# Indexer tiles between the first weighted inputs, and rotary pairs turned on VectorE, in a DMA-fed layer kernel

### What does this kernel compute?

```python
hn = rms_norm(x, norm_mix)                      # 256 tokens x 2048
qa, ka, va, qb, kb, vb, qi, ki, wi = split(hn @ w_in)
out_a = chunked_relpos_attention(rms(qa), rms(ka), va, rel_bias)        # 8 heads of 128
qb, kb = rope(rms(qb)), rope(rms(kb))           # first 32 of 128 values of a head turn in pairs
qi, ki = rope(qi), rope(ki)                     # indexer: 16 heads of 64, one key head of 64; 16 values turn
score = sum_h w_h * relu(qi_h . ki)             # top 64 admissible keys of each query
out_b = softmax(qb . kb over those keys) @ vb
h = x + concat(out_a, out_b) @ w_out
h = h + PEER(rms_norm(h))                       # query product, routing, 16 experts a head: gathered rows of u and v
h = h + sigmoid(rms_norm(h) @ w_gate) * (p @ w_proj)

def partial_rope(x, pos):                       # x1 = first half of the turned part, x2 = second half
    r1 = x1 * cos - x2 * sin
    r2 = x2 * cos + x1 * sin
```

### What was edited?

Key head 10 and its tile come ahead of indexer tiles 6 to 15. These ten tiles are used two at a time behind the first five of the eight chunk pairs of weighted_inputs(0), and the indexer's keys behind the last pair. The columns of the rotary weights are ordered on the host so that the two halves of a pair lie 32 partitions apart, and VectorE multiplies across them; the permutation matmuls are gone. Output tiles 6 and 7 are loaded to the memory of yt once value tile 7 is used, and the six places of later begin at value tile 14 (before: 13), so value tiles 13 and 10 go to the ring and output tiles 9 and 10 out of it.

```diff
-IDX_AFTER = {8: range(0, 6), 9: range(6, 16)}
+IDX_AFTER = {8: range(0, 6), 10: range(6, 16)}
-SPLIT = [*range(10), INDEX_KEYS, *range(10, NH)]
+SPLIT = [*range(11), INDEX_KEYS, *range(11, NH)]
...
+    TILES += [("idx", k) for k in IDX_AFTER.get(h, ())]
+    if h == 10:
+        TILES.append(("ki", 0))
     if h in (10, 11):
         TILES.append(("k", h + 1))
-    TILES += [("idx", k) for k in IDX_AFTER.get(h, ())]
-    if h == 9:
-        TILES.append(("ki", 0))
...
-BESIDE = [("v", t) for t in (12, 13, 10, 14, 11, 15)] + [("out", 8)] + LATE
+IN_YT = [("out", 6), ("out", 7)]
+IN_STAGE = [("v", 12)]
+IN_LATER = [("v", 14), ("v", 11), ("v", 15), ("out", 8), ("out", 9), ("out", 10)]
+BESIDE = IN_YT + IN_STAGE + IN_LATER + LATE
...
+                if (kind, k) == IN_YT[0]:
+                    sp.wait_ge(tile_used, used(("v", 7)))
-                if (kind, k) == ("v", 13):
+                if (kind, k) == IN_LATER[0]:
                     sp.wait_ge(part_used, PARTS * len(SPLIT))
...
+            high_parts(10)
             key_squares(9)
             softmax_exp(0)
             softmax_exp(1)
+            probs_evac(0, 2)
+            key_squares(10)
             high_parts(INDEX_KEYS)
-            high_parts(10)
+            y_evac(0)
+            high_parts(11)
             indexer_evac()
-            probs_evac(0, 2)
-            high_parts(11)
-            key_squares(10)
...
+            def turn_pairs(tmp, v, sin):
+                own[0] += 2
+                nc.vector.tensor_tensor(tmp[first], v[second], sin[second], ALU.mult).then_inc(dve_own, 1)
+                nc.vector.tensor_tensor(tmp[second], v[first], sin[first], ALU.mult).then_inc(dve_own, 1)
             def key_rope(h):
-                dve.wait_ge(kperm_mm, h - 7)
                 dve.wait_ge(k_evac, h + 1)
-                nc.vector.tensor_tensor(TMP[:, 0, :], ps[ROTBANK][:, 0:T], SIN[:, tab], ALU.mult).then_inc(dve_own, 1)
+                turn_pairs(TMP[:, 0, :], KT[:, h, :], SIN[:, tab])
...
+                    if m == 0:
+                        for k in IDX_AFTER[10][2 * pr:2 * pr + 2]:
+                            indexer(k)
...
-                if h >= 9:
-                    key_rotated(h - 1)
...
                 if h == 9:
                     pe.wait_ge(q_gained, 2)
-                    pe.wait_ge(rkb_ready, 1)
-                    mm(ps[2][:, 0:T].rearrange("p (i n) -> p i n", i=4), PERM, QT[:, :, 2 * Q:4 * Q], start=True,
-                       stop=True).then_inc(qperm_mm, 1)
                     scores(0)
                     scores(1)
-                    for k in IDX_AFTER[h]:
-                        indexer(k)
-                    indexer_keys()
-                    pe.wait_ge(q_roped, 1)
+                if h == 10:
+                    pe.wait_ge(rkb_ready, 1)
                     probs_transpose(0, 2)
-                if h == 10:
                     pe.wait_ge(sqk_ready, 11)
                     weighted_inputs(0)
+                    indexer_keys()
```

More of the change, by code:

```diff
@@ L58 @@
 ROT, IROT = HD // 4, IDIM // 4
+QUAD = 32
+ROPED = 2 * QUAD
+POS_ROWS = QUAD + ROT // 2
 RING = 10
@@ L104 @@
 _at = 0
-for _name, _w in (("ident", P), ("sum4", P), ("fold", Q), ("perm", P), ("iperm", IDIM), ("freq", 1), ("ifreq", 1),
+for _name, _w in (("ident", P), ("sum4", P), ("fold", Q), ("freq", 1), ("ifreq", 1),
                   ("rank", PK), ("ones", 1), ("mhalf", 1)):
@@ L165, in layer_kernel @@
     IDENT, ONES, SUM4, FOLD = (const(n) for n in ("ident", "ones", "sum4", "fold"))
-    PERM, IPERM, RANK = (const(n) for n in ("perm", "iperm", "rank"))
+    RANK = const("rank")
     MHALF = const("mhalf")
@@ L180, in pick_slot @@
         return n % SLOTS
-    areas = [cut(stage, 2 * D, D)] + [cut(later, j * D, D) for j in range(6)] + [cut(ytreg, j * D, D) for j in range(2)]
+    areas = [cut(ytreg, j * D, D) for j in range(2)] + [cut(stage, 2 * D, D)] + [cut(later, j * D, D) for j in range(6)]
+    areas += [cut(ytreg, j * D, D) for j in range(2)]
     areas += [PICKED[pick_slot(2 * PICKS - SLOTS + j)] for j in range(len(LATE) - 2)]
@@ L260, in layer_kernel @@
     XBANK = (0, 1, 2, 3, 4, 5, 6, 2)
-    SSBANK, ROTBANK = 6, 5
+    SSBANK = 6
     YBANK = ((2, 1, 0), (0, 1, 7))
@@ L279, in layer_kernel @@
     angles_ready, trig_ready = sem("angles_ready"), sem("trig_ready")
-    idx_evac, qi_tr, ki_perm, qir_ready, qi_perm = (sem(n) for n in ("idx_evac", "qi_tr", "ki_perm", "qir_ready", "qi_perm"))
+    idx_evac, qi_tr, qir_ready = (sem(n) for n in ("idx_evac", "qi_tr", "qir_ready"))
     ki_roped, qi_roped, logit_mm, reluw_ready, score_mm, mask_ready = (
         sem(n) for n in ("ki_roped", "qi_roped", "logit_mm", "reluw_ready", "score_mm", "mask_ready"))
-    sqk_ready, ssk_mm, k_evac, kperm_mm, k_roped = (sem(n) for n in ("sqk_ready", "ssk_mm", "k_evac", "kperm_mm", "k_roped"))
+    sqk_ready, ssk_mm, k_evac, k_roped = (sem(n) for n in ("sqk_ready", "ssk_mm", "k_evac", "k_roped"))
     vark_ready, rk_ready, rkx_ready, rkb_mm, rkb_ready = (
         sem(n) for n in ("vark_ready", "rk_ready", "rkx_ready", "rkb_mm", "rkb_ready"))
-    ssq4_ready, varq4_ready, rstdq4_ready, qsb_ready, q_tr, q_gained, qperm_mm, q_roped = (
-        sem(n) for n in ("ssq4_ready", "varq4_ready", "rstdq4_ready", "qsb_ready", "q_tr", "q_gained", "qperm_mm", "q_roped"))
+    ssq4_ready, varq4_ready, rstdq4_ready, qsb_ready, q_tr, q_gained, q_roped = (
+        sem(n) for n in ("ssq4_ready", "varq4_ready", "rstdq4_ready", "qsb_ready", "q_tr", "q_gained", "q_roped"))
     varq_ready, rstdq_ready, varx_ready, varh_ready, rstdh_ready = (
@@ L327, in _ @@
                 load(f"xtok{kt}", XTOK[:, kt, :], d["xtok"][:, kt, :])
-            late = {("k", 5): (("pos", POSI[0:ROT, :]),),
+            late = {("k", 5): (("pos", POSI[0:POS_ROWS, :]),),
                     ("k", 6): (("adm", ADM[0:Q, :]), ("bias", BIAS[:, :, :])),
@@ L333, in _ @@
             for kind, k in TILES:
-                if (kind, k) == ("out", 9):
+                if (kind, k) == ("out", 12):
                     sp.wait_ge(s_mm, 2)
@@ L338, in _ @@
                     load(name, dst, d[name])
-                if (kind, k) == ("v", 12):
+                if (kind, k) == IN_YT[0]:
+                    sp.wait_ge(tile_used, used(("v", 7)))
+                if (kind, k) == IN_STAGE[0]:
                     sp.wait_ge(score_mm, 1)
-                if (kind, k) == ("v", 13):
+                if (kind, k) == IN_LATER[0]:
                     sp.wait_ge(part_used, PARTS * len(SPLIT))
@@ L521, in _ @@
             softmax_exp(1)
+            probs_evac(0, 2)
+            key_squares(10)
             high_parts(INDEX_KEYS)
-            high_parts(10)
+            y_evac(0)
+            high_parts(11)
             indexer_evac()
-            probs_evac(0, 2)
-            high_parts(11)
-            key_squares(10)
+            heads_out(0)
             act.wait_ge(qi_tr, 1)
             nc.scalar.activation(QIT[0:IDIM, :], ps[7][0:IDIM, :], ACT.Copy).then_inc(qir_ready, 1)
-            y_evac(0)
-            heads_out(0)
             high_parts(12)
@@ L625, in _ @@
             seq(nc.vector.memset(ANG, 0.0))
-            seq(nc.vector.tensor_copy(ANG[0:ROT, :], POSI[0:ROT, :]))
+            seq(nc.vector.tensor_copy(ANG[0:POS_ROWS, :], POSI[0:POS_ROWS, :]))
             for a, b, f in ((TAB_K, TAB_IK, "freq"), (TAB_IK, NTAB, "ifreq")):
@@ L656, in key_spread @@
                 nc.vector.tensor_copy(RKX[:, grp % 2, :, :], KSCALE[:, grp, :].unsqueeze(2).broadcast_to([P, 8, Q])).then_inc(rkx_ready, 1)
+            first, second, both = slice(0, QUAD), slice(QUAD, ROPED), slice(0, ROPED)
+            def turn_pairs(tmp, v, sin):
+                own[0] += 2
+                nc.vector.tensor_tensor(tmp[first], v[second], sin[second], ALU.mult).then_inc(dve_own, 1)
+                nc.vector.tensor_tensor(tmp[second], v[first], sin[first], ALU.mult).then_inc(dve_own, 1)
             def key_rope(h):
-                dve.wait_ge(kperm_mm, h - 7)
                 dve.wait_ge(k_evac, h + 1)
                 tab = slice(TAB_K, TAB_K + T)
-                own[0] += 2
-                nc.vector.tensor_tensor(TMP[:, 0, :], ps[ROTBANK][:, 0:T], SIN[:, tab], ALU.mult).then_inc(dve_own, 1)
-                nc.vector.tensor_tensor(TMP[:, 1, :], KT[:, h, :], COS[:, tab], ALU.mult).then_inc(dve_own, 1)
-                dve.wait_ge(dve_own, own[0])
-                nc.vector.tensor_tensor(KT[:, h, :], TMP[:, 0, :], TMP[:, 1, :], ALU.add).then_inc(k_roped, 1)
+                turn_pairs(TMP[:, 0, :], KT[:, h, :], SIN[:, tab])
+                seq(nc.vector.tensor_tensor(TMP[both, 1, :], KT[both, h, :], COS[both, tab], ALU.mult))
+                nc.vector.tensor_tensor(KT[both, h, :], TMP[both, 0, :], TMP[both, 1, :], ALU.add).then_inc(k_roped, 1)
                 dve.wait_ge(k_roped, h - 7)
@@ L671, in own_tab @@
             def own_tab(t):
-                return t[lo, TAB_IQ:TAB_IQ + Q].unsqueeze(1).broadcast_to([IDIM, KC, Q])
```

(72 more changed lines are left out.)

### What does the profiler show before the change?

The page is one execution under the profiler, slowest core; times in us unless marked ns, Lnnn a source line. Parts: engine busy times, 40 slices in busy tenths (PEclk is TensorE's granted clock), DMA queues, the critical chain, the costliest instruction groups (busy, mean ns, idle before and its releaser), DMA issues.

```text
span 562.8 us, 7205 instructions; the slowest of 8 cores (556.4 to 562.8 us)
## 1 busy us (share of the span) xinstructions
PE 338.1 (60%) x2642; PEld 201.3 (36%) x2642; DVE 173.4 (31%) x296; ACT 86.4 (15%) x186; POOL 207.9 (37%) x149
## 2 busy tenths in 40 slices
PE   2799998869999998985556000000000665666594
PEld 2777767649889874841002000000000000000120
DVE  0900511140322742101000787777675000000101
ACT  2623234223323322100011000000001000000001
POOL 0874656506214640000000168989474332310000
PEclk9899999998999998997675555555555655555586
DMA  7999999999979979999999999999999999999994
GB/s 228 349 332 345 340 337 308 329 333 342 342 242 323 342 251 295 342 342 344 342 350 318 336 346 342 346 335 331 323 345 334 345 341 348 317 340 338 338 339 172
DMA packets 27348, 182.82 MB, mean 325 GB/s; under 512 B 3313, under 2 KB 3857, under 8 KB 6321
## 3 DMA queue, kind: packets, MB, share of 16 engines
q1 hardware_dynamic: 17810, 114.97, 60.7%
q0 software_dynamic: 9216, 67.11, 35.1%
q10 hardware_dynamic: 288, 0.27, 0.2%
HBM read 182.09 MB, written 0.26 MB: 324 GB/s over the span
## 4 chain that ended last, share of the span: by engine, by line
DMA 49%; PE 29%; DVE 7%; issue 5%; POOL 5%; ACT 2%; SPq 1%; DVEq 0%; POOLq 0%; ACTq 0%
DMA later<-in_v,expert_index 15%; DMA later<-in_u,expert_index 10%; DMA ring<-in_w_query 9%; DMA ring<-in_w_k 8%; PE bank L1005 5%; DMA later<-in_w_proj 5%; PE bank L948 3%; PE bank L944 3%; PE bank L885 3%; PE bank L945 3%; PE bank L1029 3%; POOL later L370 2%; DMA ring<-in_w_ki 1%; POOL stage L370 1%; DVE later L847 1%
## 5 line engine op out<-in xcount | busy, mean ns | idle before, releaser
L1176 PE MATMUL bank<-later,work 128*32 128x512 f32 x160 | 37.3, 1027 | 148.6 <-DVE work L852 127.2
L393 POOL TENSOR_TENSOR w_lo<-ring,w_hi 128x512 fp32r<-128x512 f32 (+1 forms) x68 | 87.7, 1310 | 80.3 <-ACT w_hi L427 79.1
L885 PE MATMUL bank<-ring,own_t 128*32 128x512 f32 x448 | 64.8, 697 | 19.2 <-DMA ring<-in_w_query 15.3
L944 PE MATMUL bank<-x_hi,w_hi 128*128 128x256 f32 x256 | 66.3, 291 | 8.4 <-ACT w_hi L427 8.4
L1176 PEld LDWEIGHTS bank<-later,work 128*32 128x32 f32 x160 | 4.8, 140 | 179.7 <-issue 179.7
L370 POOL DMA_INDIRECT later<-in_u,expert_index x20 | 40.2, 2012 | 76.1 <-DVE expert_index L836 64.0
L945 PE MATMUL bank<-x_lo,w_hi 128*128 128x256 f32 x256 | 64.8, 285 | 0.0
L944 PEld LDWEIGHTS bank<-x_hi,w_hi 128*128 128x128 f32 x256 | 49.4, 193 | 11.2 <-issue 11.0
L427 ACT ACTIVATE w_hi<-ring 128x512 fp32r<-128x512 f32 (+1 forms) x68 | 38.5, 611 | 90.3 <-DMA ring<-in_w_k 59.8
L847 DVE SCALAR_TENSOR_TENSOR later<-later,work 128x2048 f32<-128x2048 f32 x20 | 45.8, 2292 | 14.4 <-DMA later<-in_u,expert_index 14.2
L945 PEld LDWEIGHTS bank<-x_lo,w_hi 128*128 128x128 f32 x256 | 49.5, 193 | 0.1
(11 more groups left out here) (205 smaller groups left out, 346.0 us busy)
## 6 DMA issues: line engine op xcount, KB each, us to landing
ring<-in_w_k SPq DMA_DIRECT2D x16, 1024.0 KB, 22.8
ring<-in_w_q SPq DMA_DIRECT2D x16, 1024.0 KB, 24.2
ring<-in_w_query SPq DMA_DIRECT2D x16, 1024.0 KB, 26.9
ring<-in_w_out SPq DMA_DIRECT2D x15, 1024.0 KB, 19.0
ring<-in_w_v SPq DMA_DIRECT2D x10, 1024.0 KB, 21.8
ring<-in_w_gate SPq DMA_DIRECT2D x9, 1024.0 KB, 28.7
ring<-in_w_idx SPq DMA_DIRECT2D x16, 520.0 KB, 16.9
later<-in_w_v SPq DMA_DIRECT2D x5, 1024.0 KB, 13.8
```

The costliest lines, as they stand in the source:

```text
L393: nc.gpsimd.tensor_tensor(WL[:, u, 0:n], w, WH[:, u, 0:n].bitcast(F32), ALU.subtract).then_inc(lo_ready, 1)
L885: ins = mm(blocks(bank, b), lhsT, w[:, BW * b:BW * (b + 1)], start=first, stop=last)
L944: mm(dst, WH[:, u, c], XH[:, k, :], start=k == 0, stop=False)
L1176: ins = mm(blocks(PEERBANK, b), DG[:, g, :], PICKED[pick_slot(n)][:, BW * b:BW * (b + 1)], start=g == 0, stop=g == PICKS - 1)
```

### What were the times without the change?

| | before |
|---|---|
| median of three runs | 568.35 us |
| profiled execution: its own time, its span | 564.43 us, 562.8 us |
| span of the cores, shortest to longest | 556.4 to 562.8 us |
| busy share: PE, VectorE, ScalarE, GpSimd | 60%, 31%, 15%, 37% |
| bytes moved, mean rate | 182.82 MB, 325 GB/s |
| chain that ended last, share of DMA, of PE | 49%, 29% |
| a full weight tile, an indexer tile | 1024.0 KB, 520.0 KB |
| median from issue to landing: k, query, idx | 22.8, 26.9, 16.9 us |

### Faster or slower?

Run time stayed within half a per cent, down by 0.47%.

The changed kernel takes 565.28 us (median of 20 runs, 562.71 to 566.48), the kernel before 567.85 us (20 runs beside it, 565.16 to 570.47). The ratio is 0.9953, 95% interval 0.9941 to 0.9964: 2.6 us faster. In a later session the same two kernels took 562.80 and 562.87 us, ratio 1.000 (0.9983 to 1.0017). So the gain is between nothing and half a per cent, against 4 us forecast.

What follows compares the result with a forecast made beforehand. The prediction took the kernel to be bound by its DMA stream. Two closed holes less a new one, 3.2 + 3.7 - 3 = about 4 us, taken from 568.35 us gave 564.3 us, range 559.5 to 567.8 us.

Steps and rivals of the forecast that it cites:

- the three holes: DMA idle stretches: 155 to 165 us, 3.2 us; 205 to 210 us, 3.7 us; a new one of about 3 us.
- The kernel is bound by its DMA stream: Whole kernel: work taken from TensorE gains only the DMA idle time it removes; saved permutation matmuls add nothing themselves.
- The hole at 205 us: At the barrier holding value tile 13, 205 to 210 us: 3.7 us of DMA idle time closes with more tiles loaded ahead.
- The last key part comes earlier: Ahead of the barrier at 205 us: TensorE no longer waits 8.40 us for the indexer's keys.
- The first hole: Between 155 and 165 us: 3.2 us of DMA idle time, ten slots full while TensorE spends 14.01 us on weighted inputs.
- The first hole moves: From 155 to 165 us to behind the last indexer tile, near 126.5 us, until a slot frees near 128.5: about 3 us.
- The strongest way to no gain: ScalarE's new order starts weighted inputs near 131 us, new hole 8 us, time 569 us; chance of slower 0.10.
- The sum: Over the whole kernel: 3.2 + 3.7 - 3 = about 4 us less DMA idle time, passed on undiminished to the end.

Runs made afterwards that it cites:

- the memory part alone: Kernel before with only output tiles 6 and 7 in yt, later's places from value tile 14, gain matmul behind the output tiles: 558.42 us, ratio 0.9915.
- without the memory part: Changed kernel with the old places for output and value tiles; indexer tiles behind the chunks and rotation on VectorE stay: 562.81 us, ratio 0.9997.

### Why was the prediction half right?

The main cause of the small gain is shown: the change closes a hole of 4.3 to 4.7 us in the DMA stream and opens one of about 6 us. With the memory part alone the kernel took 0.9915 of the time before (558.42 us against 563.17 us); without the memory part, in the same session, 0.9997; with the whole change, in the next session, 1.000; and with the whole change but four indexer tiles used ahead of key head 10, so that the new hole is gone, 0.9892 (557.39 us).

The kernel was forecast to gain 4 us and gained 2.6 us in the first session and nothing in the second. That the first of these lies near the forecast is luck: the three holes, as measured, add up to no gain.

- **The kernel is bound by its DMA stream, and work taken from TensorE is worth only the idle time it removes: right.** With the rotation moved to VectorE alone, which takes the permutation matmuls off TensorE, the ratio was 0.9989 with 1.0 inside its interval. With four indexer tiles used earlier, TensorE's work being the same, DMA idle time fell from 6.2 us a core, in the whole change, to 0.8 us, and the time from 562.80 to 557.39 us, in two sessions on two chips; by the ratios beside each the fall is 6.1 us.
- **The hole at 205 us, 3.7 us, closes: right.** From 4.7 us a core in the mean, between 195 and 215 us, to 0.1 us. But the reason given, more places for tiles ahead of the barrier, was one of two. With the old places for the tiles and the indexer tiles still between the chunk pairs, this hole is closed too (0.1 us), since the loads were made late earlier. The two parts of the change were forecast as a sum, and they are not one.
- **The last key part comes earlier, as TensorE no longer waits 8.40 us for the indexer's keys: misread.** 8.40 us is that load from issue to landing. TensorE worked through 4.81 us of it; on that core (line L915 uses the indexer tiles, L925 the indexer's keys) it waited 2.7 us for tiles, and then 1.6 us for ScalarE to split the keys:

```profile
PE bank L915 <- DMA ring<-in_w_idx: 2.7, 3, 1.6
PE bank L925 <- ACT w_hi L427: 1.6, 1, 1.6
```

- **The first hole, 3.2 us near 160 us: mis-sized.** 3.2 us is what the slowest core lost. The mean of the eight was 1.1 us, and 0.4 us in the second profile of before; three cores of eight lost nothing there. So what closes there is worth about 1 us or less. In the first profile the three cores granted a clock of 0.50, the 1.2 GHz level, at 125 to 130 us lost 3.2, 1.7 and 1.5 us, and the two at 1.00 nothing; but with the rotation alone one core granted 0.50 there lost 0.5 us, so the clock is not all of it. The row of the slowest core:

```profile
125.00:130.00 5.00, 3.65 (x17) 3.69 (x18) 0.00 (x0) 1.33 (x4) 2.79 (x4) 0.50 1.00 336
```

- **The first hole moves and becomes about 3 us: right in kind, and this is the step that failed in size.** It measured 6.3 us in the mean, 6.6 us on the slowest core. Its start was put at 126.5 us, when the last indexer tile lands; on the slowest core the stream ran dry at about 123.4 us, and no core's share was above 0.5 in the window from 123 to 124 us. Its end was put at a freed slot at 128.5 us; the next load went out between 125.17 and 129.61 us. Two things set that moment. One is when the first chunk pair starts: 122.5 to 125.3 us instead of 126 us. The other is the clock, which the forecast left out: on the one core granted 1.00 from 120 to 135 us the pair took 1.97 us, and up to 3.65 us where the clock fell to 0.50. That core lost 3.4 us, and the two cores granted 1.00 in the second profile of the changed kernel 3.7 and 3.3 us; all others lost 4.8 to 8.4 us. An early start and a full clock are both needed: without the memory part, a core at 1.00 whose pair started at 125.07 us lost 6.8 us. So the forecast size is that of the few best cores.
- **Where the 3 us at the start of the hole come from, an estimate.** On the slowest core key head 9 landed at 106.1 us. The tiles behind it in the queue, one of 1024 KB and ten of 520 KB, are 6.4 MB or 19 us at 0.33 to 0.34 MB a us; counted on from the landing they end at about 125 us, while the share fell at 123.4 us. So the stream was some 1.5 us ahead of the landing, and a count from a landing ends too late by that much. The rest isn't explained.
- **The strongest way to no gain: ScalarE starts the weighted inputs late, near 131 us, and the hole grows to 8 us: not what happened.** TensorE did wait for ScalarE ahead of the first pair, 1.9 us on each core, but the pair started by 125.3 us. The gain was lost by the early end of the stream and by the clock.
- **The sum.** With the means in place of the numbers used: 1.1 + 4.7 - 6.3 = -0.5 us, that is no gain. This is what the second session showed (1.000).

Of the 2.6 us of the first session the cause is open. Both kernels were slower there than in the second session, the changed one by 2.5 us (565.28 against 562.80) and the kernel before by 5.0 us (567.85 against 562.87), though the changed kernel had nearly the same idle time in both (6.6 and 6.2 us). So DMA idle time between 100 and 250 us doesn't explain the difference of the sessions, and no profile of the kernel before from a run of over 565 us exists. One candidate: in that session the clock granted at 155 to 165 us was 0.81 to 0.88 on all eight cores in the profile after, between the two levels; in the later sessions it was 1.00 there, but for two cores at 0.92 and 0.93 in the profile of the rotation alone. Over all runs of the changed kernel the mean clock was 0.726 in the first session and 0.743 in the second. A slower TensorE would reach the barrier at 205 us later and lengthen the hole of the kernel before, while the changed kernel has loads in hand there. This is argued, not shown. The Trainium skill, "TensorE: Matmul & The Clock Gate", Part 1, describes a current limit that takes a whole die to 13/16 of the clock once three of its cores run dense matmuls. The 0.81 of the first session is that ratio; the later sessions don't agree with the rule of the Trainium skill: at 155 to 160 us of the second profile of the kernel before all eight cores had TensorE busy for at least 4.76 of 5 us and were granted 1.00.

For the start of a transfer the Trainium skill, "DMA: Bandwidth & Descriptors", Latency and other measured facts, gives about 0.6 us to the first byte of a load issued by SyncE. Here it took longer: on the slowest core the load went out at 129.07 us and the share was 0.00 in the window from 129 to 130 us, at least 0.9 us; on core 3 it went out at 127.07 us and the share was still 0.00 from 128 to 129 us, at least 1.9 us.

### What carries over to other kernels?

In a kernel fed by DMA, follow the ring's slots and not the engines: each tile moved behind other work holds its slot longer, and a tile of half the bytes holds a whole slot while covering half the time of transfer. Before tiles are used later, count which load waits for the first of them, and when the loads issued up to it have run out; four tiles used by 118 us, and not from 128 us on, were worth 3 to 6 us here. Read a hole on all cores and not on one (3.2 us on one core was 1.1 us in the mean), and ask at which granted clock the work that ends the hole will run. Don't add the gains of two holes in a row: a stream made late at the first does not run dry at the second.

### What did the runs show of the hardware?

- A short wait of TensorE was followed by the lower clock on some cores and not on others. In the changed kernel TensorE waited 1.9 us for ScalarE ahead of the first chunk pair on all eight cores. Core 2 was granted 1.00 behind it and took 1.97 us for the eight matmuls of the first chunk pair; core 3 was granted 0.50 at 123 to 126 us and took 3.65 us for the same eight.
- DMA engines that had stood idle moved less at first at a full share: on the slowest core, between 131 and 137 us, the share was 0.92 to 1.20 and the rate 242 to 324 GB/s, against 337 to 345 GB/s at 120 to 123 us. The first loads behind the hole were the indexer's keys (512 KB) and, 0.63 us later, a key tile of 1024 KB; the keys landed 4.86 us from their issue.
- The same kernel before took 567.85 us in one session and 563.17 and 562.87 us in two others, on two different chips, 0.9% apart. Ratios from different sessions differ by half a per cent as well (0.9953 and 1.000, with intervals that do not meet), so the interval of one session doesn't hold in another.
- VectorE multiplied operands that start 32 partitions apart, and in place of three operations a key head took four, with no cost in time to be seen: VectorE was busy 180.8 us instead of 173.4 us, and with this part alone the kernel took 0.9989 of the time before.
